# Where filler matmuls and early output splits stand beside the last attention pair of a layer

## What was changed

The two memory-query pieces that ran in the first job unit's second slot and in the second unit move to the third unit (token group 0). The output pieces of the fourth unit move to the decoded unit. The early splits move back by one to two units, in the order 6, 0, 1, 2, 3, 4, and the low half of tile 4 goes from GpSimd to VectorE. No arithmetic is added or removed.

```diff
-BESIDE_LAST = (2, 1, 0, 0, 0)
+BESIDE_LAST = (1, 0, 2, 0, 0)
...
-OUT_POOL = (6, 0, 1, 2, 3, 4)
-
-OUT_PARTS = {"A": (0, 0, 0, 2, 1, 2, 1, 1, 1, 1), "B": (0, 0, 0, 1, 2, 0, 2, 1, 2, 1)}
+OUT_POOL = (6, 0, 1, 2, 3)
+
+OUT_PARTS = {"A": (0, 0, 0, 0, 2, 2, 1, 1, 2, 1), "B": (0, 0, 0, 0, 2, 1, 2, 1, 2, 1)}
...
-                if at == 3:
+                if at == 4:
                     parts_of_out = self.out_sides(u.job.layer, out)
-                if at >= 3:
+                if at >= 4:
                     sides = parts_of_out[sum(count[:at]):sum(count[:at + 1])]
...
         if out and job is jobs[-2]:
-            early = {1: {n - 1: (6,)}, 2: {n - 1: (1, 2)}}.get(at, {})
+            early = {3: {2: (1,)}}.get(at, {})
...
-                if out and job is jobs[-2] and at in (2, 3):
-                    self.early_y(job.layer, (0,) if at == 2 else (3, 4))
+                if out and job is jobs[-2] and at >= 3:
+                    self.early_y(job.layer, (6, 0) if at == 3 else (2, 3))
...
+                if out and job is jobs[-2] and at == 4:
+                    self.early_y(job.layer, (4,))
```

## The program it belongs to

```python
for i in range(DEPTH):
    h = _rmsnorm(x, norm_g[i])
    u = h @ (w_in_a, w_in_b, w_in_c)[kind][j]
    ...
    mo = _mem_attend(mq, mem_k[i], mem_v[i])
    y = jnp.concatenate([br, mo], axis=-1) * jax.nn.silu(gate)
    x = x + y @ w_out[i]
```

## The kernel as it stood

| | |
|---|---|
| median of 3 runs | 2879.12 us (2877.56 to 2880.3) |
| profiled execution | 2879.12 us, span 2877.3 us |
| granted TensorE clock, mean | 0.978 |
| TensorE matmul busy | 2724.1 us, 95% |
| VectorE / ScalarE / GpSimd busy | 46% / 46% / 25% |

### Profiler output for the unedited kernel

How to read it: one execution, slowest core, us unless ns; L and a number is a source line. 1 busy time by engine, 2 the same in 40 slices (tenths; PEclk the granted TensorE clock), 3 DMA queues, 4 the chain that set the end, 5 groups by cost and what they waited for, 6 DMA issues and landing times.

```text
span 2877.3 us, 46736 instructions
## 1 busy us (share of the span) xinstructions
PE 2724.1 (95%) x18936; PEld 2556.6 (89%) x18936; DVE 1330.8 (46%) x3234; ACT 1326.6 (46%) x2851; POOL 732.1 (25%) x402
## 2 busy tenths in 40 slices
PE   7999999989999999989999989999899999999897
PEld 5999999979999999979998878888799999999786
DVE  4045555564215565664415255555523055555643
ACT  4244544453325555562334356666523244444531
POOL 0232222234222222231521122222052222222413
PEclk9999999989999999999999999999899999999998
DMA  4111111114111121113311000000142111111211
GB/s 149 58 54 58 47 47 47 47 51 160 67 48 64 53 69 59 53 62 117 101 52 46 26 28 12 11 13 3 67 155 72 49 47 47 58 47 47 72 61 68
DMA packets 58630, 171.98 MB, mean 60 GB/s; under 512 B 6769, under 2 KB 15473, under 8 KB 57905
## 3 DMA queue, kind: packets, MB, share of 16 engines
q1 hardware_dynamic: 58416, 169.01, 17.1%
HBM read 135.06 MB, written 33.92 MB: 59 GB/s over the span
## 4 chain that ended last, share of the span: by engine, by line
PE 76%; ACT 9%; DVE 8%; issue 3%; POOL 3%; DMA 1%; SPq 0%; DVEq 0%; ACTq 0%
PE acc L1874 40%; PE acc L1964 11%; PE turned L1923 6%; PE scores L1907 5%; PE scores L1751 4%; ACT prob L1270 4%; PE acc L1821 4%; DVE prob L1561 2%; PE turned L1751 2%; PE scores L1896 1%; DVE pt_split L1590 1%; PE scores L1728 1%; DVE y_sb L1619 1%; ACT pt_split L1282 1%; POOL w_lo L1650 1%
## 5 line engine op out<-in xcount | busy, mean ns | idle before, releaser
L1874 PE MATMUL acc<-h_split,w_hi 128*128 128x352 f32 (+2 forms) x5220 | 980.3, 328 | 26.9 <-DVE w_rest L1482 9.3
L1874 PEld LDWEIGHTS acc<-h_split,w_hi 128*128 128x128 f32 x5220 | 845.7, 189 | 58.5 <-issue 15.2
L1650 POOL TENSOR_TENSOR w_lo<-w_raw,w_hi 128x1024 fp32r<-128x1024 f32 (+2 forms) x154 | 333.6, 2168 | 1514.7 <-ACT w_hi L1168 1514.7
L1590 DVE TENSOR_TENSOR pt_split<-turned,pt_split 128x512 fp32r<-128x512 f32 (+4 forms) x564 | 303.5, 552 | 545.2 <-ACT pt_split L1282 544.1
L1561 DVE CUSTOM_DVE_ANT_0 prob<-scores,bias 128x256 f32<-128x256 f32 (+9 forms) x576 | 337.9, 633 | 410.9 <-PE scores L1907 388.1
L1874 PE MATMUL acc<-h_split,w_lo 128*128 128x352 f32 (+2 forms) x2610 | 511.9, 324 | 0.0
L1964 PE MATMUL acc<-pt_split,v_split 128*64 128x256 f32 (+5 forms) x3486 | 477.7, 273 | 16.3 <-DVE v_split L1599 7.3
L1270 ACT ACTIVATE prob<-prob,stat 128x256 f32<-128x256 f32 (+9 forms) x468 | 303.8, 650 | 294.2 <-DVE stat L1561 294.0
L1874 PEld LDWEIGHTS acc<-h_split,w_lo 128*128 128x128 f32 x2610 | 435.9, 189 | 0.0
L1964 PEld LDWEIGHTS acc<-pt_split,v_split 128*64 128x64 f32 (+1 forms) x3486 | 388.5, 154 | 31.2 <-ACT pt_split L1282 12.7
L1282 ACT ACTIVATE pt_split<-turned 128x512 fp32r<-128x512 f32 (+4 forms) x564 | 261.7, 482 | 238.7 <-PE turned L1923 237.8
(11 more groups left out here) (142 smaller groups left out, 2920.1 us busy)
## 6 DMA issues: line engine op xcount, KB each, us to landing
w_raw<-w SPq DMA_DIRECT2D x132, 512.0 KB, 3.8
x_scr<-y_sb SPq DMA_DIRECT2D x24, 528.0 KB, 5.5
y_sb<-x_scr SPq DMA_DIRECT2D x24, 528.0 KB, 7.9
y_sb<-x_in SPq DMA_DIRECT2D x16, 528.0 KB, 10.7
mw_raw<-w SPq DMA_DIRECT2D x16, 512.0 KB, 8.1
bias<-rel_in SPq DMA_DIRECT2D x24, 320.0 KB, 4.3
raw<-kcache SPq DMA_DIRECT2D x18, 256.0 KB, 4.0
v_cache<-vcache SPq DMA_DIRECT2D x18, 256.0 KB, 4.0
```

The costliest lines, as they stand in the source:

```text
L1590: ins = dve.tensor_tensor(pt[0:rows, chunk.p % 2, 1, c0:c0 + n], t_ps[chunk.a % 2][0:rows, c0:c0 + n], pt[0:rows, chunk.p % 2, 0, c0:c0 + ...
L1650: pool.tensor_tensor(w_lo[:, n % 2, 0:wide], w_raw[:, n % 2, 0:wide], w_hi[:, n % 2, 0:wide].bitcast(F32), ALU.subtract).then_inc(wlo_made ...
L1874: ins = pe.matmul(acc[s.bank][:, 0:s.cols], w[ws][:, 128 * k:128 * k + 128], x(xs, k), start=(k, y) == products[0], stop=(k, y) == product ...
```

## Forecast, written ahead of the run

TensorE bounds the kernel, so only its idle and slow-clock time can shrink. Per layer 11 us gained, less 1.5, 2.5 and 2.5, nets 4.5 to 5; 13 taken for three layers gives 2866 us, range 2854 to 2876.

## Timing with the edit

New time over old: 1.0062, so slower.

The change made the kernel slower: 2896.44 us median of 4 runs (2891.87 to 2906.21) against 2879.71 us before in the same measurement, a ratio of 1.0062 with a 95% interval of 1.0046 to 1.0079.

What follows compares the result with a forecast made beforehand.

Steps and rivals of the forecast that it cites:

- third unit, gained: Third unit of the last mixer pair: two memory-query pieces cover both softmax waits, 8 us, plus 3 us clock loss: 11 per layer.
- first unit, given back: First unit, which gives up a memory-query piece: the prediction put no cost on it.
- second unit, given back: Second unit loses its memory-query piece and already has 0.7 us idle: 1.5 us per layer given back.
- fourth unit, given back: Fourth unit loses its output pieces while ScalarE still copies gated tiles in it: 2.5 us per layer given back.
- decoded unit, given back: Decoded unit: the first output piece may wait for GpSimd's low halves, 2.45 us each: 2.5 us per layer given back.
- The strongest way to the other side: Fourth unit stalls, loses clock; output pieces queue behind GpSimd's splits and residual reloads: 13 us back against 11, 2885 us; slower 0.05.

## Afterwards

### Why the prediction was wrong

It said 2866 us, 13 us faster; the kernel became 16.7 us slower (ratio 1.0062). Filling the third unit's waits worked in kind. What failed was the price of what moved behind it: the first output piece waiting for late splits, the fourth unit left without pieces, and the first unit's lost piece, which was put at nothing.

The terms, in us per layer, read from unit lengths in the two traces. Where a unit lost or gained matmuls, they are taken at the 0.16 us from start to start that full clock shows:

| term | forecast | layer 0 | layer 1 | layer 3 |
|---|---|---|---|---|
| third unit, gained | 11 | 9.6 | 8.1 | 9.5 |
| first unit, given back | 0 | 0.9 | 1.8 | 2.4 |
| second unit, given back | 1.5 | 1.6 | 1.8 | 1.6 |
| fourth unit, given back | 2.5 | 4.7 | 3.7 | 5.3 |
| decoded unit, given back | 2.5 | 7.8 | 6.9 | 7.3 |

What was given back, less what the third unit gained, with -1.1, -0.6 and +0.3 us for the memory job behind, is the 4.3, 5.5 and 7.3 us by which the three stages became longer.

**The third unit, right in kind, somewhat high in size.** The forecast put two memory-query pieces into the third unit and took 8 us of waiting and 3 us of low clock off each layer. (Taken straight from the busy times and clocks of its rows, 5.90 us at 0.75 and 15.25 at 0.79, the low clock is worth 4.7 us, not 3.) In layer 0 the waits of 3.7 and 4.9 us did vanish, and TensorE was busy 12.60 of 12.60 us. The low clock left the third unit but not the stage: it was 0.75 and 0.79 in the third and fourth unit before, 0.76 and 0.81 in the fourth and decoded one after. The first unit lost a piece too, and TensorE then waited 0.57, 0.49 and 1.35 us in it. So units one to three together became shorter by 7.2 us in layer 0 (42.8 to 35.6), 4.5 in layer 1 and 5.5 in layer 3, not by 9.5.

**The fourth unit, a mis-sized term.** The forecast gave back 2.5 us for it. In layer 0 its output pieces were 36 matmuls, 5.8 us, and taking them out shortened the unit by 1.0 us. Their other role had been to cover work of other engines. Without them TensorE waits 1.28 us for VectorE's reading of the last unit's output, 1.41 us for ScalarE and 2.57 us for VectorE. With the output pieces moved and nothing else, the kernel took 2893.4 us, 0.38% more than before.

**The decoded unit, the largest miss.** The forecast gave back 2.5 us for the first output piece waiting behind GpSimd's low halves. In layer 0 the unit went from 7.7 to 18.4 us, of which the extra output work, 36 matmuls in place of 18, is 2.9. In layer 1, with no extra output work, it went from 12.46 to 19.33. In layer 0 TensorE waits 1.96 us for tile 4's high half, which is ScalarE's, 1.61 us for its low half, which is VectorE's, and 0.69 us for the accumulator, and then runs at 1.2 GHz. With the late splits added to the moved output pieces the kernel took 2905.4 us, 12 us more than with those pieces moved alone.

**Main cause.** The change exposes the early splits of the gated output, which TensorE has to wait for. They are six copies of about 1.07 us on ScalarE and six subtractions per layer, of which GpSimd made six before (about 2.45 us each) and five after. They used to run partly in the third unit, where TensorE waited for the softmax anyway, and partly under the output pieces of the fourth. The change puts them where there are none (the fourth unit), and right ahead of the matmuls that need them (the decoded unit), because the pieces that now fill the third unit read the memory that the splits overwrite. Cutting GpSimd's subtractions to 32 of 1056 tokens, at the same places, took 14 us off the change (1.0062 to 1.0014); cutting ScalarE's copies too took another 10 us (to 0.9979). So 24 us of the changed kernel are exposed split work, against a net loss of 16.7. The kernel before pays part of this too, and how much was not run: an estimate from its third unit, which became 2.4, 1.0 and 3.1 us shorter when late splits left it, is some 6.5 us.

GpSimd's share acts through VectorE as far as the traces show: no wait of TensorE in the fourth and the decoded unit of layer 0 is for GpSimd or a DMA, while a scaling of the probabilities took 2.65 us beside GpSimd, and 0.48 us when the low halves were short. Both long scalings end within 0.3 us after a GpSimd low half. The Trainium skill, page "SBUF — State Buffer", section "Who interferes with whom", says that VectorE and GpSimd share one pair of ports under an exclusive lock: a `tensor_scalar` in a two-port mode contends for it with GpSimd, and so does a VectorE instruction with two SBUF inputs while the GpSimd instruction reads SBUF; whichever issues first holds the pair for its whole instruction and the other is blocked. The traces agree with it in these ends. The forecast left this price out, though the kernel before had a scaling of 2.71 us in its third unit beside GpSimd; where GpSimd's work would go, and what it would slow there, was not asked.

**The strongest way to the other side** was named in kind: a fourth unit without filler that loses its clock, and output pieces that wait for late splits, at 2885 us. It had a chance of only 0.05, it named GpSimd's queue where the piece waited for ScalarE and VectorE, and its time was still 11 us too low. The row that should have raised it was the fourth unit's own: GpSimd busy 11.26 and ScalarE 8.09 of 15.3 us while TensorE never waited, so the pieces about to leave were covering something.

What stays open: with almost no split work the fourth unit of layer 0 takes 11.39 us against 15.29 less 5.8 = 9.5 with its pieces taken off. In it TensorE still waits 1.42 us behind ScalarE's exponentials and 1.3 us behind the split of a weight tile, which moved there with the memory-query pieces and which no run puts back alone; the granted clock was 0.85. The decoded unit takes 13.71 us there against 10.6 by the same working. Layer 1, with its other mixer, was read from unit lengths and clocks only.

### What to carry to other kernels

A filler piece that fits a visible wait is taken from somewhere: before it is moved, look at what the other engines do in the stretch it leaves, even where TensorE shows no wait there, because covered work is seen only in those engines' columns. Then follow the memory: if the moved piece reads what later work overwrites, all of that work moves behind it, and its price where it lands belongs in the sum. When work on one engine slows another, a shortened copy of it in the same place prices it; here moving it to another engine did not, since it brought its own queue.

### What the runs showed of the hardware

A VectorE scaling of 32x544 float32 took 0.48 us alone and 2.65 us with a GpSimd subtraction of 128x1056 under way, one of 128x256 took 2.52 us instead of 0.35, and VectorE's own subtraction of 128x1056 (two inputs in SBUF) 3.14 us instead of 1.25:

```profile
602.10 3.14 DVE L1381 TENSOR_TENSOR h_split<-y_sb,h_split 128x1056 fp32r<-128x1056 f32 x1 [1.04 <-ACT h_split L1232]
604.08 2.89 POOL L1682 TENSOR_TENSOR q_split<-q_raw,q_split 128x800 fp32r<-128x800 f32 x1
```

These lines are from the kernel that makes the splits as early as the memory allows, where a GpSimd low half ran from 601.68 to 604.11 us. It is no slowdown in proportion: each ended about when the GpSimd instruction did, plus its own time or less. It goes the other way too: the next GpSimd instruction, which took 1.90 us elsewhere, took 2.89 while VectorE's subtraction ran on to 605.24. The row maxima, which VectorE reads from PSUM, kept their 0.71 us beside the same GpSimd work.
